# Reordering the engine programs of a chunked delta-rule recurrence, so that one piece of other work stands between two products of the triangular inverse

## The edit

The change reorders the engines' programs within a step; no arithmetic is altered. TensorE: both halves of R now stand ahead of `doubled(1)`, `gram` comes between `level` and `doubled` at levels 2 and 3, S stands ahead of `level(3)`, the state half of Y ahead of `level(4)` and its other half behind it. VectorE: the masking of one gram is split into its two banks, one ahead of and one behind the transposes of `doubled(2)` or `doubled(3)`; the attention roots go behind `level(1)` and to the end of the step. ScalarE: the removal copies are spread over levels 2 and 3, and the copy of `doubled(5)` comes ahead of that of the turned keys. GpSimd: the state decay comes ahead of the masks of levels 1 to 5, and it now waits for Y, which reads the state that it overwrites.

```diff
@@ -964,51 +964,54 @@
                     m, y = n % 2, seq_ and with_y(l, n)
                     if inv:
                         level(1, n + 1)
-                    if seq_ and n > 0:
-                        pe.wait_ge(ev("s_ready"), (STEPS - 1) * l + n)
-                        small(("R", l, n), tokens(Za, n), of(S), P_SEQ, straight, end=False
-                              ).then_inc(ev("straight"), 1)
-                    if inv:
-                        doubled(1, n + 1)
                     if seq_:
+                        if n > 0:
+                            pe.wait_ge(ev("s_ready"), (STEPS - 1) * l + n)
+                            small(("R", l, n), tokens(Za, n), of(S), P_SEQ, straight, end=False
+                                  ).then_inc(ev("straight"), 1)
                         banks.released(pe, ("VT", l, n))
                         if n > 0:
                             after_straight(n, 0)
                         small(("R", l, n), lambda d, cc, h: GHT[n % 3][d][halves[d], h, cc, 0, :],
                               lambda d, cc, h: VU[d][halves[d], cc, h, :], P_SEQ, straight, begin=n == 0)
-                    if pre:
-                        gram(n + 2, 0)
                     if inv:
-                        level(2, n + 1)
+                        doubled(1, n + 1)
                     if seq_:
                         banks.released(pe, ("R", l, n))
                         banks.released(pe, ("XT", l, n, LEVELS - 1))
                         small(("U", l, n), of(XT[m]), of(RHS), P_SEQ, to_stack)
                     if inv:
+                        level(2, n + 1)
+                    if pre:
+                        gram(n + 2, 0)
+                    if inv:
                         doubled(2, n + 1)
-                    if pre:
-                        gram(n + 2, 1)
-                    if y and n > 0:
-                        small(("Y", l, n), of(S), tokens(Ra, n), P_OUT, straight, end=False
-                              ).then_inc(ev("straight"), 1)
-                    if inv:
-                        level(3, n + 1)
                     if seq_:
                         banks.released(pe, ("U", l, n))
                     if seq_ and n < STEPS - 1:
                         banks.released(pe, ("KB", l, n))
                         small(("S", l, n), lambda d, cc, h: KB[d][:, cc, h, :], lambda d, cc, h: VU[d][:, cc, h, :],
                               P_SEQ, straight)
+                    if inv:
+                        level(3, n + 1)
+                    if pre:
+                        gram(n + 2, 1)
+                    if inv:
+                        doubled(3, n + 1)
+                    if y and n > 0:
+                        pe.wait_ge(ev("s_ready"), (STEPS - 1) * l + n)
+                        small(("Y", l, n), of(S), tokens(Ra, n), P_OUT, straight, end=False
+                              ).then_inc(ev("straight"), 1)
+                    if inv:
+                        level(4, n + 1)
                     if y:
                         if n > 0:
                             after_straight(n, 1)
                         small(("Y", l, n), lambda d, cc, h: VU[d][:, cc, h, :],
                               lambda d, cc, h: GHT[n % 3][d][:, h, cc, 1, :], P_OUT, straight, begin=n == 0)
                     if inv:
-                        doubled(3, n + 1)
-                        level(4, n + 1)
+                        doubled(4, n + 1)
                         values_turned(n + 1)
-                        doubled(4, n + 1)
                         level(5, n + 1)
                         keys_turned(n + 1)
                         doubled(5, n + 1)
@@ -1584,7 +1587,7 @@
                     exchanged(XT[n % 2], XI[:, 1].rearrange("p a b -> p (a b)")).then_inc(ev("xt_copied"), 1)
 
                 for n in range(-2, STEPS):
-                    inv = 0 <= n + 1 < STEPS
+                    inv, pre = 0 <= n + 1 < STEPS, n + 2 < STEPS
                     if n >= 0:
                         out_of(("R", l, n), RHS)
                     if inv:
@@ -1593,18 +1596,20 @@
                         rows_of_u(n)
                     if inv:
                         doubled(2, n + 1)
-                    if n + 2 < STEPS:
+                    if pre:
                         removal(n + 2, 0)
+                    if inv:
+                        doubled(3, n + 1)
+                    if pre:
                         removal(n + 2, 1)
                     if inv:
-                        doubled(3, n + 1)
+                        doubled(4, n + 1)
                         rows_of_v(n + 1)
-                        doubled(4, n + 1)
-                    if n + 2 < STEPS:
+                    if pre:
                         begun(n + 2)
                     if inv:
+                        doubled(5, n + 1)
                         copy_out(("KB", l, n + 1), KBs, lambda _: pair(P_OUT, 512))
-                        doubled(5, n + 1)
 
             def finish(l):
                 t0 = first(l)
@@ -2030,20 +2035,20 @@
 
                 flat = lambda t, d: t[:, d].rearrange("p a b -> p (a b)")
 
-                def gram(n, d):
+                def gram(n, d, h):
 
                     banks.see(dve, ("GH", l, n, d))
...
+                    if h:
+                        banks.done(ins, ("GH", l, n, d))
 
                 def level(b, n):
 
@@ -2111,28 +2116,29 @@
                         level(1, n + 1)
                         attention_root()
                         doubled(1, n + 1)
-                    if pre:
-                        gram(n + 2, 0)
+                    for b in range(2, 4):
+                        if inv:
+                            level(b, n + 1)
+                        if pre:
+                            gram(n + 2, b - 2, 0)
+                        if inv:
+                            doubled(b, n + 1)
+                        if pre:
+                            gram(n + 2, b - 2, 1)
                     if inv:
-                        level(2, n + 1)
-                        doubled(2, n + 1)
-                    if pre:
-                        gram(n + 2, 1)
-                    if inv:
-                        level(3, n + 1)
-                        attention_root()
+                        level(4, n + 1)
                     if 0 <= n < STEPS - 1:
                         state(n)
                     if inv:
-                        doubled(3, n + 1)
+                        doubled(4, n + 1)
                     if n >= 0 and with_y(l, n):
                         outputs(n)
                     if inv:
-                        level(4, n + 1)
-                        doubled(4, n + 1)
                         level(5, n + 1)
                     if pre:
                         first_turn(n + 2)
+                    if inv:
+                        attention_root()
 
             def finish(l):
                 t0 = first(l)
@@ -2428,12 +2434,12 @@
                     if pre:
                         level_mask(n + 2, 0)
                         begun(n + 2)
-                        for b in range(1, 4):
-                            level_mask(n + 2, b)
                     if 0 <= n < STEPS - 1:
+                        if with_y(l, n):
+                            banks.see(pool, ("Y", l, n))
                         decayed(n)
                     if pre:
-                        for b in range(4, LEVELS):
+                        for b in range(1, LEVELS):
                             level_mask(n + 2, b)
 
             def feed_forward():
```

More of the change, by code:

```diff
@@ L2031, in chunks @@
                 flat = lambda t, d: t[:, d].rearrange("p a b -> p (a b)")
-                def gram(n, d):
+                def gram(n, d, h):
                     banks.see(dve, ("GH", l, n, d))
[L2036 to L2046, removed]
+                    bank = psum[P_OUT + h].rearrange("p (c a b) -> p c a b", c=CC, a=2)
+                    to = GHT[n % 3][d][:, h]
+                    if with_y(l, n):
+                        m = masks[:, d, 0:2, :].rearrange("p a b -> p (a b)").unsqueeze(1).broadcast_to([P, CC, P])
+                        ins = v.tensor_tensor(to.rearrange("p c a b -> p c (a b)"),
+                                              bank.rearrange("p c a b -> p c (a b)"), m, ALU.mult)
+                    else:
+                        m = masks[:, d, 0:1, :].broadcast_to([P, CC, CH])
+                        ins = v.tensor_tensor(to[:, :, 0, :], bank[:, :, 0, :], m, ALU.mult)
+                    if h:
+                        banks.done(ins, ("GH", l, n, d))
                 def level(b, n):
```

## The computation

```python
def step(s, inp):
    r_t, w_t, k_t, v_t, kk_t, a_t = inp
    sa = jnp.einsum("bhvk,bhk->bhv", s, -kk_t)
    s = (s * w_t[:, :, None, :] + sa[..., None] * (kk_t * a_t)[:, :, None, :]
         + v_t[..., None] * k_t[:, :, None, :])
    return s, jnp.einsum("bhvk,bhk->bhv", s, r_t)
...
s_fin, ys = lax.scan(step, s0, xs, reverse=reverse)
```

## Baseline

| what | value |
| --- | --- |
| median of 3 runs | 2454.27 us (2453.45 to 2456.26) |
| the profiled execution | 2453.31 us, its span 2450.0 us |
| recurrence of layer 0, about 310 to 490 us of the span | eight steps; the spacing of GpSimd's first mask in the middle steps is 20.3 to 21.3 us |
| recurrence of layer 1, about 1182 to 1352 us | the same spacing is 17.2 and 17.8 us, then 21.1, 17.5 and 20.6 us |
| window of 20.30 us from 372.70 us, one step | TensorE busy 15.50 us, VectorE 12.59, ScalarE 12.37, GpSimd 9.88; granted clock 1.00 |

### Its profile

The page is one execution under the profiler, slowest core; times in us unless marked ns, Lnnn a source line. Parts: engine busy times, 40 slices in busy tenths (PEclk is TensorE's granted clock), DMA queues, the critical chain, the costliest instruction groups (busy, mean ns, idle before and its releaser), DMA issues.

```text
span 2450.0 us, 43502 instructions
## 1 busy us (share of the span) xinstructions
PE 2258.1 (92%) x17639; PEld 1715.9 (70%) x17639; DVE 1585.4 (65%) x1871; ACT 1287.5 (53%) x1556; POOL 165.9 (7%) x162
## 2 busy tenths in 40 slices
PE   5999867798999999999677899999999999999997
PEld 3446456645888786556567678888888888888886
DVE  3474556524333333574465379898989898989897
ACT  3341456503222223443466267777777777777774
POOL 0000044300000000000254000000000000000000
PEclk9999989999999999999799989999999999999998
DMA  8122700043323226221000859999999999999997
GB/s 302 56 86 69 270 7 4 28 200 103 97 92 103 86 82 231 72 87 52 2 21 4 327 211 357 348 367 343 366 341 369 342 363 344 363 346 371 339 368 253
DMA packets 234852, 500.43 MB, mean 204 GB/s; under 512 B 9446, under 2 KB 78332, under 8 KB 227676
## 3 DMA queue, kind: packets, MB, share of 16 engines
q1 hardware_dynamic: 232544, 484.24, 54.9%
q10 hardware_dynamic: 2172, 14.20, 1.5%
HBM read 492.12 MB, written 6.29 MB: 203 GB/s over the span
## 4 chain that ended last, share of the span: by engine, by line
PE 85%; ACT 5%; DVE 4%; issue 2%; POOL 2%; DMA 1%; ACTq 0%; POOLq 0%; DVEq 0%
PE ps L603 18%; PE ps L605 17%; PE ps L604 17%; PE ps L692 11%; PE ps L596 7%; PE ps L885 3%; PE ps L631 2%; PE ps L1178 1%; POOL tail L2412 1%; ACT tail L1565 1%; PE ps L1221 1%; ACT tail L1559 1%; PE ps L1028 1%; PE ps L1187 1%; PE ps L933 1%
## 5 line engine op out<-in xcount | busy, mean ns | idle before, releaser
L2316 DVE TENSOR_TENSOR weight_parts<-front,weight_parts 128x2048 fp32r<-128x2048 f32 x336 | 767.8, 2289 | 101.5 <-ACT weight_parts L1683 97.6
L1683 ACT ACTIVATE weight_parts<-front 128x2048 fp32r<-128x2048 f32 x336 | 643.7, 1920 | 252.5 <-PE ps L605 252.4
L603 PE MATMUL ps<-weight_parts,token_parts 128*128 128x512 f32 x1344 | 533.1, 397 | 1.8 <-issue 1.8
L604 PE MATMUL ps<-weight_parts,token_parts 128*128 128x512 f32 x1344 | 524.8, 390 | 0.0
L605 PE MATMUL ps<-weight_parts,token_parts 128*128 128x512 f32 x1344 | 524.6, 390 | 0.0
L603 PEld LDWEIGHTS ps<-weight_parts,token_parts 128*128 128x128 f32 x1344 | 253.1, 188 | 56.2 <-DVE weight_parts L2316 4.5
L605 PEld LDWEIGHTS ps<-weight_parts,token_parts 128*128 128x128 f32 x1344 | 252.8, 188 | 54.8
L604 PEld LDWEIGHTS ps<-weight_parts,token_parts 128*128 128x128 f32 x1344 | 253.2, 188 | 49.2
L692 PE MATMUL ps<-front,tail 128*128 128x512 f32 (+3 forms) x704 | 278.8, 551 | 6.5 <-ACT front L1387 4.4
L692 PEld LDWEIGHTS ps<-front,tail 128*128 128x128 f32 (+1 forms) x704 | 131.2, 189 | 145.0 <-issue 136.4
L885 PE MATMUL ps<-tail 64*64 64x64 f32 (+1 forms) x6976 | 159.7, 229 | 78.5 <-POOL tail L2412 32.7
(11 more groups left out here) (268 smaller groups left out, 2404.3 us busy)
## 6 DMA issues: line engine op xcount, KB each, us to landing
front<-in_exp_w SPq DMA_DIRECT2D x345, 1024.0 KB, 6.9
tail<-in_ffn_w SPq DMA_DIRECT2D x30, 1024.0 KB, 5.1
tail<-in_ada_w SPq DMA_DIRECT2D x27, 1024.0 KB, 8.6
tail<-in_w_in SPq DMA_DIRECT2D x24, 1024.0 KB, 5.1
front<-in_ada_w SPq DMA_DIRECT2D x21, 1024.0 KB, 10.5
tail<-in_w_out SPq DMA_DIRECT2D x8, 1024.0 KB, 5.2
parked_x<-front ACTq DMA_DIRECT2D x2, 2048.0 KB, 11.1
front<-parked_x ACTq DMA_DIRECT2D x2, 2048.0 KB, 8.5
```

Source lines behind the costliest of these rows:

```text
L603: mm(view, a_hi, b_hi, start=start, stop=False)
L604: mm(view, a_lo, b_hi, start=False, stop=False)
L1683: f_(whi[k % PARTS], at(A_RING2 + (k % RING2) * SLOT2, SLOT2), ACT.Copy).then_inc(cnt["act"].sem, 1)
L2316: ins = v.tensor_tensor(wlo[k % PARTS], at(A_RING2 + (k % RING2) * SLOT2, SLOT2), whi[k % PARTS], ALU.subtract)
```

## A guess before measuring

The prediction took the inverse's in-order chain, no full engine, as the bound: about 4.5 us leave and 2.4 enter a step, about ten steps gain 2 us each, 20 off 2454.3, giving 2434 us, 8 in 10 between 2418 and 2447.

## Timing with the edit

The kernel needs nearly the same time, 0.28% less.

The changed kernel takes 2449.39 us (median of 20 runs, 2438.33 to 2455.11) against 2455.41 us (20 runs, 2451.61 to 2460.97). The ratio is 0.9972 with a 95% interval of 0.9962 to 0.9982: 6 us or 0.28% less, beyond the uncertainty, and a third of the 20 us forecast. The profiled execution took 2448.35 us, span 2446.1 us.

The account below looks back on a forecast made before the run.

Parts of the forecast that it names:

- no engine is full: Layer 0: a step takes about 20.9 us with TensorE busy some 15.5 us of it, so no engine is full.
- the step is the inverse's chain: The step is the inverse's chain, five times product, identity, product, transposes, plus whatever the in-order programs put into it.
- GpSimd's rows in it are not the cause: GpSimd's rows look like the cause, but the level 4 mask was made a step earlier; the wait is VectorE's transposes.
- the copy of the turned keys leaves the chain: Ahead of the level 5 copy: this 1.02 us copy, holding the bank the next first doubling needs, leaves each step.
- the masking, the root and the products ahead of level 3 leave it: Per step, about 0.8 us masking before level 2's identity, 0.94 root, about 2 products leave; grams add about 0.45 per level.
- Y's first half waits for its bank: In front of level 4: Y's first half waits for the last half of the gram masking, adding about 1.2 us.
- GpSimd's state decay costs up to 1.20 us: On GpSimd, the decay of 1.20 us comes in ahead of the level 1 mask, with removal late in the step.
- The sum: Per step: together about 4.5 us leave the chain and about 2.4 come in, giving some 18.3 us with outputs.
- about ten steps gain 2 us each: Over the kernel: about ten steps gain 2 us each, 20 us out of 2454.3.
- steps without outputs gain nothing: In layer 1, steps without outputs (17.2 us) gain nothing.
- the rival by which GpSimd sets the pace: Late removal makes GpSimd the pace, 4.9 us and more per step; steps grow about 1 us, 2468 us; slower 0.09.

## Review

### Why the prediction was wrong

The forecast was 2434 us (2418 to 2447), the time is 2449.39 us. The direction was right, and so was the main reason for it; one term of the saving did not come, and one cost was put at nothing.

- **That no engine is full, that the step is the inverse's chain, and that GpSimd's rows in it are not the cause.** This held for the steps with outputs. The stretch from level 2's transposes to level 3's, where products and VectorE work of other chunks (a gram and its masking, both halves of the outputs Y, the new state S, an attention root) had stood, fell from 6.74 to 3.62 us; this is the main cause of the gain. A middle step without gaps inside products fell from 20.30 to 18.56 us; 18.3 was forecast.
- **That the copy of the turned keys leaves the chain, 1.02 us per step.** This step failed. The stretch that held the copy, from level 4's transposes to the next level 1's, went from 6.02 to 6.31 us: the same change put the copies of the turned values (1.20 us) ahead of the level 5 copy on ScalarE, and the second half of R (the first product of the sequential part) ahead of the first doubling on TensorE. The forecast had neither. The keys' copy itself came to stand ahead of R's copy: the two take 1.51 us, and U, the product that reads R, waits 0.84 us for them, with level 2 behind U in TensorE's program. With this part alone undone the kernel took 2450.96 us, 1.6 us more and within the uncertainty, where some ten steps at 1.02 us would be 10.
- **That the masking, the root and the products ahead of level 3 leave it, about 0.8, 0.94 and 2 us, for grams inside the levels at 0.45 us each.** The two stretches gained 0.52 and 3.12 us, with the grams inside the levels already paid for in them: 3.64 us, against 2.84 forecast.
- **That Y's first half waits for its bank, 1.2 us ahead of level 4.** It does: the stretch grew by 1.61 us.
- **That GpSimd's state decay costs up to 1.20 us ahead of the level 1 mask.** In the middle step it cost nothing: the product behind level 1's starts 3.53 us after level 4's transposes before and 3.55 us after.
- **The sum.** The savings as listed add up to 4.76 us, the costs to 3.30 us, and not to 4.5 and 2.4; and 20.9 less the stated difference of 2.1 is 18.8, not 18.3. The middle step came close to 18.3 partly by luck, as the keys' copy saved too little and the decay cost nothing.
- **That about ten steps gain 2 us each, 20 us.** This step failed too: the forecast took the step as a chain of work and waits alone, and TensorE's supply of instructions stood in it at nothing. TensorE's program comes in blocks of 256 instructions, and at the end of a block it stood still inside a product until the next was there. Such gaps, counted from one weight load's start to the next's where they exceed 0.29 us, sum to 8.1 us over both layers before and 15.2 us after. The two layer 0 steps of 20.28 and 21.31 us hold 2.3 and 3.5 us of them, the step of 18.56 us none. That they are the blocks was shown by shifting the program by 128 instructions, with the same work in the same order: all gaps of layer 0 moved by 128 in the count, their sum over both layers fell to 10.4 us, and the time to 2443.89 us; by 64, 12.4 us and 2446.30 us. The kernel before with the same 128 instructions took 2459.43 us, no gain, its gaps 5.5 us: in both positions the denser order has nearly twice the gaps.
- **That steps without outputs gain nothing.** This held: two such steps of layer 1 took 17.2 and 17.8 us before and 17.9 and 17.7 us after. There the rival by which GpSimd sets the pace came true in small. The chain of waits of the changed kernel in that stretch runs from the removal copy through GpSimd's mask, start, decay and level 1 mask (start us, us, what):

```profile
1222.67 0.42 ACT tail L1562
...
1223.23 1.29 POOL tail L2418
...
1224.67 1.28 POOL tail L2427
1225.95 1.16 POOL tail L2403 x2
1227.11 1.23 POOL tail L2418
1228.34 0.04 issue
1228.38 1.64 PE ps L885 x64
```

How the missing 14 us divide is not shown. The gaps grew by 7.1 us and the keys' copy was to save about 10, but the two cannot be added: with the keys' copy put back the gaps summed to 11.5 us instead of 15.2, so the 1.6 us that this cost may hide more, and in the kernel before 2.6 us of gaps fewer saved no time. Layer 1's recurrence, 1.7 us longer than before, also ran at a lower granted clock in two windows of the changed kernel (0.85 from 1258.77 to 1281.67 us, 0.80 from 1337.27 to 1350.00; the same two stretches of the kernel before 0.92 and 1.00), and no run tells what that cost. The step that fills the pipeline, 18.2 us after and 15.5 before, is no part of it: with its grams put back the kernel took 2448.12 us, within the uncertainty of 2449.39.

What also stays open is when a block is asked for: in the steps of layer 0 of the changed kernel the packet that brings the next one came 0.3 to 3.6 us after the boundary before it, and no run here varied that.

### What to carry to other kernels

Spread other work over the waits of an in-order chain, one piece between two links, and count each leg of the chain before and after; a copy moved off one wait must be followed to the next reader on its engine's queue, as it may only change whom it delays, and so must what the same change puts in its place. Where a step is hundreds of tiny matmuls, count TensorE's instructions too: here a step of 573 matmuls and as many weight loads, brought down to 18.6 us, ran into their supply, which ate part of what the chain gave. When a change of order gains less than its steps say, try the same program shifted by some dozens of instructions, with the old kernel shifted too as a control, before other theories.

### What the runs showed of the hardware

TensorE's instructions come in blocks of 256, 16 KB a packet: all gaps inside layer 0's products lie at one place modulo 256, and a shift of the program by 64 or 128 instructions moved them by as much. In these small float32 products a block is not always there in time: the gaps are 0.3 to 2.6 us, and in layer 0 of the changed kernel the first instruction behind one runs 2.2 to 2.9 us after the packet. The Trainium skill, "Runtime: NRT & Kernel Launch", section "Instruction fetch mechanics", says that the refill goes in blocks of 16 KiB, 256 instructions, fetched while the block before runs, and that the cost of a boundary is mostly hidden. This case agrees on the size of a block; on the cost the measurement decides, up to 2.6 us at a boundary here.

A gap can cost more than itself. In layer 1 of the changed kernel TensorE stands still inside a product, and the products behind it run slower (timeline of TensorE):

```profile
1267.20 1.19 PE L885 MATMUL ps<-tail 64*64 64x64 f32 x53 [0.33 <-ACT tail L1315]
1270.70 0.69 PE L885 MATMUL ps<-tail 64*64 64x64 f32 x11 [2.32 <-issue]
1271.32 2.08 PE L920 MATMUL ps<-front 64*128 64x128 f32 x16
1273.33 3.84 PE L885 MATMUL ps<-tail 64*64 64x64 f32 x96
```

The 16 gram matmuls take 2.08 us against 1.16 us elsewhere in the trace. The granted clock is 0.50 from 1269.90 to 1276.70 us, the lower level of 1.2 GHz; over the whole step it is 0.85, and with the program shifted by 128 instructions the same step has 1.00 and takes 18.22 instead of 22.90 us. It does not follow every gap: with the keys' copy put back, the gap at the same place was 1.9 us and the clock stayed at 1.00 behind it.
